# Second block: twelve of the sixteen gate tiles computed inside the selected attention

### Which function is being tuned?

```python
h = rmsnorm(x, norm_mix[i])
z = h @ w_in[i]
u, qf, kvf, ng, mg = jnp.split(z, splits, axis=-1)
a = u[..., :D_CONV] * jax.nn.sigmoid(u[..., D_CONV:])
a = causal_dwconv(a, conv_dw_w[i], conv_dw_b[i])
a = jax.nn.silu(layernorm(a, conv_ln_g[i], conv_ln_b[i]))
y_conv = a @ w_conv_out[i]
...
o = nsa_attention(q, k_cmp, v_cmp, k_s, v_s, k_w, v_w, nsa_gates, rel_bias)
y_attn = o @ w_attn_out[i]
y = jax.nn.sigmoid(mg[..., :d]) * y_conv + jax.nn.sigmoid(mg[..., d:]) * y_attn
x = x + y @ w_out[i]
```

### Which lines change?

Twelve of the sixteen gate tiles (`w_gates_2[0:12]`) leave the chain and are computed within the attention. `Beside` issues six of their matmuls a step, right after the scores (288 in 48 steps), into one PSUM bank of its own. Their weights are loaded by the sync queue one tile at a time into two buffers, split by the scalar engine (high part) and GpSimd (low part) in halves of four slabs, and each finished tile is multiplied by the row scale and evicted by the vector engine every fourth step. The `warm` products in the attention go. To make room the scores rotate through three PSUM banks in place of four, so that the scores of step p wait for the maximum of the first head of step p-1 and of the second head of step p-2 (before: of both heads of p-2). The gates take the place of `z`, whose memory is kept longer. The chain computes the remaining four gate tiles, and `LateSigmoid` takes the sigmoid of the twelve in its first four slabs, three a slab.

```diff
+class Beside:
+    def __init__(self, nc, w, x, out, ahead, following, made, scale=None):
...
+        self.made, self.N, self.R = made, len(out), 4
...
+    def sp(self, sp, start, stop):
+        for n in range(start, stop):
+            sp.wait_ge(self.lo_ready, 2 * n - 2)
+            sp.dma_start(self.wbuf[n % 2][:], self.w[n, 0]).then_inc(self.w_loaded[n % 2], 16)
...
+    def pe(self, pe, step):
+        while self.issued < self.made(step):
+            n, k, q = self.issued // 24, self.issued % 24 // 3, self.issued % 3
+            h = 2 * n + k // 4
+            if n > 0 and k == 0 and q == 0:
+                pe.wait_ge(self.evicted, n)
+            if k % 4 == 0 and q == 0:
+                pe.wait_ge(self.lo_ready, h + 1)
+            wt = (self.whi, self.whi, self.wlo)[q][h % self.R]
+            mm = self.nc.tensor.matmul(self.acc[:], wt[:, k % 4, :], self.x[1 if q == 1 else 0][k], start=(k == 0 and q == 0), stop=(k == 7 and q == 2))
+            if k % 4 == 3 and q == 2:
+                mm.then_inc(self.w_used, 1)
+            self.issued += 1
+
+    def high(self, act, step):
+        while self.split < 2 * self.N and 12 * self.split < self.made(step):
...
+            self.nc.scalar.activation(self.whi[h % self.R][:], self.wbuf[n % 2][:, 4 * (h % 2):4 * (h % 2) + 4, :], ACT.Copy).then_inc(self.hi_ready, 1)
+            self.split += 1
+
+    def low(self, pool):
+        for h in range(2 * self.N):
+            pool.wait_ge(self.hi_ready, h + 1)
+            self.nc.gpsimd.tensor_tensor(self.wlo[h % self.R][:], self.wbuf[h // 2 % 2][:, 4 * (h % 2):4 * (h % 2) + 4, :],
+                                         self.whi[h % self.R][:].bitcast(F32), ALU.subtract).then_inc(self.lo_ready, 1)
+
+    def evict_scaled(self, dve, step):
+        while self.kept < self.N and 24 * (self.kept + 1) <= self.made(step):
+            dve.wait_ge(self.w_used, 2 * self.kept + 2)
+            self.nc.vector.tensor_tensor(self.out[self.kept], self.acc[:], self.scale[:], ALU.mult).then_inc(self.evicted, 1)
+            self.kept += 1
...
+class LateSigmoid:
...
+    def act(self, act, s):
+        if s < self.slabs:
+            N = len(self.x)
+            for t in self.x[N * s // self.slabs:N * (s + 1) // self.slabs]:
+                self.nc.scalar.activation(t, t, ACT.Sigmoid).then_inc(self.done, 1)
+
+    def dve(self, dve, s):
+        if s == self.slabs - 1:
+            dve.wait_ge(self.done, len(self.x))
...
-        ps_s = [[s.ps("ps_s", [P, BANK]) for _ in range(2)] for _ in range(2)]
+        ps_s = [s.ps("ps_s", [P, BANK]) for _ in range(3)]
...
             def _(pe):
...
-                    for e in range(2):
-                        if p > 1:
-                            pe.wait_ge(top_ready[e], p - 1)
-                    warm(nc, ps_s[0][p % 2], busy, 14 if p == 0 else 4 if br == 2 else 1)
+                    if p > 1:
+                        pe.wait_ge(top_ready[1], p - 1)
+                    if p > 0:
+                        pe.wait_ge(top_ready[0], p)
                     for e in range(2):
...
-                        nc.tensor.matmul(ps_s[e][p % 2][:, 0:n], ...
+                        nc.tensor.matmul(ps_s[(2 * p + e) % 3][:, 0:n], ...
...
                     if p < NP:
                         scores(p)
+                        beside.pe(pe, p)
...
                 copy(sig[:], ng, ACT.Sigmoid).then_inc(sig_ready, 1)
+                beside.high(act, 1)
...
                     if p < NP:
+                        beside.high(act, p + 3)
                         powers(p)
...
+            @block.gpsimd
+            def _(pool):
+                beside.low(pool)
...
             def _(dve):
...
                         turned_weights(p - 2)
+                    if p < NP:
+                        beside.evict_scaled(dve, p)
...
+            z, z_round = overlaid(nc, m1, "z", [P, 19, T2])
+            gates, joined = (tile_list(t[:, 0:16, :]) for t in (z, z_round))
+            joined = (joined[0:8], joined[8:16])
...
-                z = act(m2, "z", 19)
...
-                nsa_attention(nc, c, z[:, 8:12, :], z[:, 12:18, :], z[:, 18, :], far, near, bias_cmp, k_cmp, v_cmp, o, steps, now[0][0])
-            gates, joined = (tile_list(t) for t in overlaid(nc, m1, "gates", [P, 16, T2]))
-            joined = (joined[0:8], joined[8:16])
+                beside = Beside(nc, a["w_gates_2"], now, gates[0:12], ahead.take(), a["w_gates_2"][12:], lambda p: min(6 * (p + 1), 24 * 12), norm[0])
+                nsa_attention(nc, c, z[:, 8:12, :], z[:, 12:18, :], z[:, 18, :], far, near, bias_cmp, k_cmp, v_cmp, o, steps, beside)
...
-            chain(nc, ones, [Job(a["w_gates_2"], now, "sigmoid", dst=gates, scaled=True),
+            chain(nc, ones, [Job(a["w_gates_2"][12:], now, "sigmoid", dst=gates[12:], scaled=True),
...
-                             Job(a["w_out_2"], joined, "add", dst=xs, other=xs, source=2, fold=to_ffn)], T2, norm, ahead=ahead.take(), following=a["ffn_up_2"], ring=3, side=ConvNorm(nc, c, conv))
+                             Job(a["w_out_2"], joined, "add", dst=xs, other=xs, source=2, fold=to_ffn)], T2, norm, ahead=ahead.take(), following=a["ffn_up_2"], ring=3,
+                  side=Both(LateSigmoid(nc, gates[0:12], 4), ConvNorm(nc, c, conv)))
```

More of the change, by code:

```diff
@@ L101, in tile_list, with prepare, sp_first, sp_last @@
     return [ap[:, k, :] for k in range(ap.shape[1])]
+class Beside:
+    def __init__(self, nc, w, x, out, ahead, following, made, scale=None):
+        self.nc, self.w, self.x, self.out, self.following, self.scale = nc, w, x, out, following, scale
+        self.place, self.first_loaded, self.times = ahead
+        self.made, self.N, self.R = made, len(out), 4
+        self.issued = self.split = self.kept = 0
+    def prepare(self, s):
+        self.wbuf = [self.place, s.sb("wbuf", [P, 8, P])]
+        self.whi, self.wlo = ([s.sb(n, [P, 4, P], F32R) for _ in range(self.R)] for n in ("whi", "wlo"))
+        self.acc = s.ps("acc", [P, BANK])
+        self.w_loaded = [s.sem("w_loaded") for _ in range(2)]
+        self.hi_ready, self.lo_ready, self.w_used, self.evicted = (s.sem(n) for n in ("hi_ready", "lo_ready", "w_used", "evicted"))
+    def sp_first(self, sp):
+        if self.times == 1:
+            sp.dma_start(self.wbuf[0][:], self.w[0, 0]).then_inc(self.first_loaded, 16)
+        sp.dma_start(self.wbuf[1][:], self.w[1, 0]).then_inc(self.w_loaded[1], 16)
+    def sp(self, sp, start, stop):
+        for n in range(start, stop):
+            sp.wait_ge(self.lo_ready, 2 * n - 2)
+            sp.dma_start(self.wbuf[n % 2][:], self.w[n, 0]).then_inc(self.w_loaded[n % 2], 16)
+    def sp_last(self, sp):
+        n = self.following.shape[3]
+        sp.wait_ge(self.lo_ready, 2 * self.N)
+        sp.dma_start(self.place[:, 0:n, :], self.following[0, 0]).then_inc(self.first_loaded, 16)
+    def pe(self, pe, step):
[13 more added lines that the diff above has]
+        while self.split < 2 * self.N and 12 * self.split < self.made(step):
+            h, n = self.split, self.split // 2
+            if h % 2 == 0:
+                act.wait_ge(*((self.first_loaded, 16 * self.times) if n == 0 else (self.w_loaded[n % 2], 16 * ((n + 1) // 2))))
+            if h >= self.R:
+                act.wait_ge(self.w_used, h - self.R + 1)
+            self.nc.scalar.activation(self.whi[h % self.R][:], self.wbuf[n % 2][:, 4 * (h % 2):4 * (h % 2) + 4, :], ACT.Copy).then_inc(self.hi_ready, 1)
[10 more added lines that the diff above has]
+            self.kept += 1
+    def evict(self, act, step):
+        while self.kept < self.N and 24 * (self.kept + 1) <= self.made(step):
+            act.wait_ge(self.w_used, 2 * self.kept + 2)
+            self.nc.scalar.activation(self.out[self.kept], self.acc[:], ACT.Copy).then_inc(self.evicted, 1)
+            self.kept += 1
@@ new lines, with __init__, prepare, pe @@
+class LateSigmoid:
+    def __init__(self, nc, x, slabs):
+        self.nc, self.x, self.slabs = nc, x, slabs
+    def prepare(self, s_, evicted_d):
+        self.done = s_.sem("sigmoid_done")
+    def pe(self, pe, s, stat):
+        pass
+    def act(self, act, s):
[6 more added lines that the diff above has]
+            dve.wait_ge(self.done, len(self.x))
@@ L2087, in _, with nsa_attention @@
                 nc.scalar.activation(v_cmp[:], ps_v[0:NC2, 0:P], ACT.Copy).then_inc(copied, 1)
-def nsa_attention(nc, c, q, kv, ng, far, near, bias_cmp, k_cmp, v_cmp, o, conv, busy):
+def nsa_attention(nc, c, q, kv, ng, far, near, bias_cmp, k_cmp, v_cmp, o, conv, beside):
     assert T2 // 64 <= 16 and T2 <= 512
@@ L2107, in nsa_attention @@
         parts, joined = [s.sb("parts", [P, 2, 3, 64]) for _ in range(2)], [s.sb("joined", [P, 2, 64]) for _ in range(2)]
-        ps_s = [[s.ps("ps_s", [P, BANK]) for _ in range(2)] for _ in range(2)]
+        ps_s = [s.ps("ps_s", [P, BANK]) for _ in range(3)]
         ps_t, ps_o = [s.ps("ps_t", [P, BANK]) for _ in range(2)], [s.ps("ps_o", [P, BANK]) for _ in range(2)]
```

(17 more changed lines are left out.)

### What does the profiler show before the change?

How to read it: one execution, slowest core, us unless ns; L and a number is a source line. 1 busy time by engine, 2 the same in 40 slices (tenths; PEclk the granted TensorE clock), 3 DMA queues, 4 the chain that set the end, 5 groups by cost and what they waited for, 6 DMA issues and landing times. The chain is left out here.

```text
span 3676.3 us, 57266 instructions
## 1 busy us (share of the span) xinstructions
PE 3363.3 (91%) x24193; PEld 2748.5 (75%) x24193; DVE 2025.1 (55%) x3289; ACT 1230.3 (33%) x2142; POOL 203.8 (6%) x171
## 2 busy tenths in 40 slices
PE   7978999988999999888999998978699889999998
PEld 6868888956888888656677776866578587878886
DVE  4875654565355344577546776356736545464342
ACT  4542332254334233214433222234412234233231
POOL 2213220010000000000000000000100020000000
PEclk9989998988999999989999999989799889999999
DMA  4431103201322222520122222312022003233231
GB/s 147 156 124 48 48 19 116 69 1 52 97 93 92 98 92 80 145 72 13 47 75 92 86 86 93 99 59 93 13 92 95 1 2 109 78 106 98 93 97 58
DMA packets 99462, 287.84 MB, mean 78 GB/s; under 512 B 19738, under 2 KB 23962, under 8 KB 97160
## 3 DMA queue, kind: packets, MB, share of 16 engines
q1 hardware_dynamic: 93104, 269.43, 22.6%
q10 hardware_dynamic: 6104, 14.75, 1.6%
HBM read 264.22 MB, written 19.89 MB: 77 GB/s over the span
## 5 line engine op out<-in xcount | busy, mean ns | idle before, releaser
L240 PE MATMUL acc<-h_hi,whi 128*128 128x512 f32 x1992 | 800.5, 402 | 65.4 <-DVE wlo L432 43.0
L240 PE MATMUL acc<-h_hi,wlo 128*128 128x512 f32 x1992 | 791.1, 397 | 0.0
L240 PE MATMUL acc<-h_lo,whi 128*128 128x512 f32 x1928 | 770.0, 399 | 0.0
L240 PEld LDWEIGHTS acc<-h_hi,whi 128*128 128x128 f32 x1992 | 379.1, 190 | 176.0 <-DVE wlo L432 45.3
L338 DVE TENSOR_TENSOR wlo<-wbuf,whi 128x1024 fp32r<-128x1024 f32 (+3 forms) x277 | 318.6, 1150 | 272.9 <-ACT whi L256 270.5
L240 PEld LDWEIGHTS acc<-h_hi,wlo 128*128 128x128 f32 x1992 | 379.3, 190 | 87.8
L240 PEld LDWEIGHTS acc<-h_lo,whi 128*128 128x128 f32 x1928 | 366.8, 190 | 86.2 <-issue 2.9
L256 ACT ACTIVATE whi<-wbuf 128x1024 fp32r<-128x1024 f32 (+3 forms) x277 | 274.5, 991 | 347.4 <-PE acc L240 318.3
L240 PE MATMUL acc<-arena_round,whi 128*128 128x512 f32 x736 | 236.6, 392 | 4.8 <-DVE arena_round L398 4.8
L338 DVE TENSOR_TENSOR wlo<-ahead,whi 128x1024 fp32r<-128x1024 f32 (+3 forms) x132 | 152.3, 1154 | 140.9 <-ACT whi L256 140.2
L256 ACT ACTIVATE whi<-ahead 128x1024 fp32r<-128x1024 f32 (+3 forms) x132 | 131.4, 995 | 174.7 <-PE acc L240 168.3
(11 more groups left out here) (748 smaller groups left out, 6265.7 us busy)
## 6 DMA issues: line engine op xcount, KB each, us to landing
wbuf<-in_mlp_out SPq DMA_DIRECT2D x46, 512.0 KB, 3.3
wbuf<-in_mlp_in SPq DMA_DIRECT2D x45, 512.0 KB, 3.3
wbuf<-in_w_gates SPq DMA_DIRECT2D x38, 512.0 KB, 3.4
wbuf<-in_ffn_up SPq DMA_DIRECT2D x29, 512.0 KB, 3.3
wbuf<-in_w_qkv SPq DMA_DIRECT2D x23, 512.0 KB, 3.4
rwkv_factors<-factors SPq DMA_DIRECT2D x8, 1320.0 KB, 4.6
ahead<-in_mlp_in SPq DMA_DIRECT2D x19, 512.0 KB, 3.4
wbuf<-in_w_rwkv SPq DMA_DIRECT2D x18, 512.0 KB, 5.7
```

What stands on the lines that cost most here:

```text
L240: mm = nc.tensor.matmul(acc[t % NB][:, 0:T], wt[s % ring][:, k - a, :], xt, start=(kx == 0 and q == 0), stop=(kx == job.K - 1 and q == 2))
```

### How fast was the old version?

| what | value |
|---|---|
| time, median of 3 runs | 3678.36 us (3672.93 to 3681.27) |
| span of the profiled execution | 3676.3 us |
| matmul engine (PE) busy | 3363.3 us, 91% |
| weight loads (PEld) busy | 2748.5 us, 75% |
| vector engine (DVE) busy | 2025.1 us, 55% |
| scalar engine (ACT) busy | 1230.3 us, 33% |
| GpSimd (POOL) busy | 203.8 us, 6% |
| mean granted TensorE clock | 0.950 |

### Faster or slower?

The edit saved 0.73% of the run time.

The changed kernel takes 3650.2 us (median of 4 runs, 3648.47 to 3653.58), against 3677.66 us before (4 runs): a ratio of 0.9927, 95% interval 0.9913 to 0.9941. It is faster by about 27 us; the prediction was 3653 us. The span of the profiled execution falls from 3676.3 to 3647.3 us.

What follows compares the result with a forecast made beforehand. The prediction took the matmul engine as nearly the bound where the change acts. Its terms, -66 - 3 + 36 + 8 = -25 us, gave about 3653 us, range 3638 to 3672.

Steps and rivals of the forecast that it cites:

- Twelve tiles off the chain give back 66 us: Chain after the attention: twelve gate tiles of 24 matmuls at 0.230 us each leave, giving back 66 us.
- The attention loop grows by 36 us: Attention loop: 193 products more at 0.230 us, 44 us if no idle time is filled, 30 if all; 36 taken.
- The loop starts some 3 us earlier: Ahead of the first scores: dropping fourteen unused products starts the loop some 3 us earlier, at a lower clock.
- The unused products were treated as pure time that goes: Attention: 109 unused products leave, 95 of them subtracted from the 288 added in the loop, at 0.230 us each.
- The twelve sigmoids in four slabs cost 8 us of matmul waits: Chain's first four slabs: sigmoids of 0.63 us each join normalization and weight splitting on the scalar engine, 8 us of waits.
- The way to the slower side: Attention loop with three banks: a chain of waits, 288 products (66 us) in series, about 3688 us; chance of slower 0.06.

### Why was the prediction right, and which of its steps were not?

The forecast was 3653 us, faster; measured were 3650.2 us against 3677.66, a ratio of 0.9927 (0.9913 to 0.9941). The main cause is an exchange on the matmul engine: the twelve gate tiles leave the chain behind the attention, in which that engine runs nearly back to back (the stretch from the last compressed-branch scores to the first eviction of the attention's output projection falls by 57.6 us, from 114.8 to 57.2), and enter an attention loop in which it was idle for 14.5 of 139 us and ran products that nothing reads. The loop, from the first to the last compressed-branch scores, grows by only 28.4 us, from 137.0 to 165.4. With the unused products put back beside the gate tiles the loop took 184.4 us and the kernel 3673.06 us, against 3680.39 for the kernel before in the same measurement. So, in that order, 7 us come from moving the tiles into the loop, and most of the gain, some 20 us, is the place that the unused products then leave.

- Twelve tiles off the chain give back 66 us (24 matmuls of 0.230 us each). Held, as the matmuls' own time: with the end of the convolution's normalization left out of the changed kernel, which makes a wait there, the stretch was 66.1 us shorter than before the change. The agreement to a tenth is partly chance, since the kernel before had a wait of 1.6 us at the same work.
- The attention loop grows by 36 us, of a range of 30 to 44. The mechanism held, the size was off: measured were 28.4 us, below the range. Two things were mis-sized. The added products in the loop were counted as 193; between the scores of step 2 and of step 47 there are 6 x 45 = 270 new ones, and 90 unused ones went, which makes 180 more, which at 0.230 us make 41.4 us. And of the idle time only 8 us were taken as filled, while 41.4 - 28.4 = 13 us of the added work did not lengthen the loop; idle time of the matmul engine fell by 9.1 of these, from 14.5 to 5.4 us. The other 4 us stay open; a granted clock of 1.00 in the loop against 0.98 would be worth 0.02 x 137 = 2.7 us, by estimate.
- The loop starts some 3 us earlier, since fourteen unused products ahead of it go. Measured: 1.7 us, from 11.9 to 10.2 us between the scaling of the queries and the first compressed-branch scores. The term left out the gate products of the first two steps: with the unused products taken out of the kernel before and no gate tiles added, this stretch was 1656.5 - 1649.8 = 6.7 us.
- The unused products were treated as pure time that goes. This step was incomplete in a way that the sum hid. Taking them out of the kernel before, with nothing in their place, made it slower: 3702.41 us against 3680.39, ratio 1.0051 (1.0034 to 1.0068), because the granted clock in the loop fell from 0.98 to 0.61 and the loop grew from 137.0 to 159.4 us. They could go without loss because the gate tiles' matmuls stand where they stood: with those the granted clock is 0.99.
- The twelve sigmoids in four slabs cost 8 us of matmul waits. The size was right by luck, and the cause wrong. The chain gave back 57.6 of 66.2 us, 8.6 short, at one place: the matmul engine waits there for 7.8 us (1.6 before) for the low part of a weight slab, and the first eviction stands behind that low part on the vector engine. With the sigmoids left out the stretch was 56.1 us, only 1.1 shorter, a wait of 6.2 us stayed, and the last eviction of that projection came no earlier (76.2 us behind the last scores, 76.0 with the sigmoids). With the root, reciprocal, products and silu of the convolution's normalization left out instead, it was 48.7 us, 8.5 shorter, and the wait was gone. That work, 8.9 us on the scalar engine, stood there before too, and the traces show why it now costs more (no run varied this by itself). Before, the weights that were split ahead of it were those of gate tiles, 24 matmuls or 5.5 us each; now they are slabs of the output projection, 12 matmuls or 2.8 us each, and two of them are used up before the next split. Each of the two runs that left work out is a single profiled run; with the unused products put back, where the chain is unchanged, the stretch was 58.0 us and the wait again 7.8, so 8.5 us is clear of the differences between runs, and 1.1 us hardly is.
- The way to the slower side was that with three score banks each step's scores would wait for the maximum of the step before, so that all 288 gate products stood in series. Those waits came to 1.0 us in the whole loop.

The sum came within 3 us of the time although the loop was forecast 7.6 us too long: the forecast took 1.3 us too much off the start and put what the chain loses 0.6 us too low, and in the profiled run the work ahead of the change took 1.8 us longer, as it varies from run to run. That the total is this close is in part luck.

### What carries over to other kernels?

Here products that nothing reads kept the clock up, and they were a place for real ones: neither adding work next to them (3673 us) nor taking them away (3702 us) did what replacing them did (3650 us, against 3678 to 3680 before). A cost that is taken out together with a replacement has to be priced with the replacement there: alone, taking it out had the other sign here. When tiles leave a stage that runs a side task between its slabs, check how much work is split ahead of the longest piece of that task: here the piece stayed at 8.9 us, but the cover of 11 us became 5.5.

### What did the runs show of the hardware?

Two kinds of the vector engine's operations on two SBUF operands ran longer where GpSimd was working. Timeline of the changed kernel: one product that makes `share` took 1.22 us, beside a GpSimd subtraction from 1697.90 to 1699.17.

```profile
1697.90 1.27 POOL L162 TENSOR_TENSOR wlo<-ahead,whi 128x512 fp32r<-128x512 f32 x1 [5.38 <-ACT whi L156]
1697.97 1.22 DVE L2399 TENSOR_TENSOR share<-share,gate 128x6 f32<-128x6 f32 x1
```
```profile
L2399 DVE TENSOR_TENSOR share<-share,gate x16: 165/166/1220, 1673.4 to 1831.4; 128x6 f32<-128x6 f32 x16
```
```profile
L2290 DVE TENSOR_TENSOR share<-share,gate x16: 165/166/166, 1669.7 to 1801.9; 128x6 f32<-128x6 f32 x16
```

The median of this product is 166 ns (second fence: the source-line view, ns min/median/max); in the kernel before, where GpSimd did nothing in the attention, the longest of the sixteen is 166 ns (third fence: the tile view). The long one ended at 1699.19, GpSimd's at 1699.17. Steps of the convolution took 814 ns on average in the attention against 739 before. The longest, 1857 ns from 1658.19, stood beside a GpSimd subtraction from 1658.21 to 1659.50; before, none of them in the attention took more than 746 ns. The Trainium skill's page "SBUF — State Buffer", section "Who interferes with whom", says that a vector operation with two SBUF inputs contends with a GpSimd operation that reads SBUF, over a shared port pair that is an exclusive lock; this trace agrees, with 1.22 us beside the subtraction against 166 ns. The vector engine was busy for 121.9 of 170 us, and no run here shows what these longer operations cost.
